# A mixture-of-experts layer: expert rows weighted, gated and added to their residual at eviction, and a combine that only adds two rows

## The chip, the cores and the metric

One core of a Trainium2 chip runs the whole kernel. The metric is the device time of one execution in microseconds; before the change it is 2645.95 us, the median of three runs (2642.81 to 2648.5).

## The reference

The kernel computes one layer of an encoder on 2048 tokens of 1024 features in float32: a mixer sub-layer (RWKV-7 heads and sliding-window attention, then an output projection) and a channel sub-layer, a mixture of 32 experts of which each token uses two. The change lies in the second:

```python
x1 = x + gt1 * mixer(x)                                    # residual after the first sub-layer
h  = rms_norm(x1, norm2_g) * (1 + sc2) + sh2               # what the router and the experts read
grp, grp_gate = top-1 of 4 groups, by softmax              # router, one row per token
top_val, top_idx = lax.top_k(exp_logits[grp], 2)
top_w = softmax(top_val) * grp_gate
y_e = (silu(h @ w1[e]) * (h @ w3[e])) @ w2[e]              # expert e, inner width 512
out = x1 + gt2 * (top_w[0] * y_e0 + top_w[1] * y_e1)
```

`gt2` is one row of 1024 numbers, the same for all tokens. The kernel's `xn2` is x1 divided by its root mean square; `s2` and `b2` hold the scale and shift that make h of it.

## The kernel before, in words

The program has four parts: `pass1` and `pass2` (the mixer, the norm and the router, tile by tile of 128 tokens), `experts` and `combine`. Each part is a block of hand-written programs, one for each engine, that meet through counters (semaphores); no scheduler orders them.

`pass2` leaves x1, xn2 and, by way of a DRAM buffer `gates`, gt2 in DRAM; the weights `top_w` and the chosen experts stay in SBUF. It works in steps in which each engine has named duties (`norm2`, `ss2` and so on).

`experts` first sorts the 4096 pairs of token and expert into *blocks* of 128 rows, four lanes of 32 rows, each lane of one expert. A table of what row holds which token is made on TensorE: for 8 pairs of columns at a time (`COLS_PER_TURN`) DVE writes one-hot matrices and TensorE multiplies them (lines 1800 to 1805 and 2034 to 2044). Here 36 blocks are used, of at most 40 (`NB`). Then all engines loop over the blocks:

- SyncE streams the weights: a lane's expert has three pieces of 2 MB (`wex`, line 1743), two for the up projections and one for the down projection. A load waits until TensorE has counted enough `phases` (its three signals in a block) to free the slot. A lane whose expert stays takes no new load, so loads come in bursts.
- GpSimd (lines 1751 to 1775) gathers the next block's rows of xn2 by an indirect DMA into the one buffer `xg` once TensorE has transposed the last ones (`x_turned`), and scatters the finished rows `ysb` to `y` in DRAM, also by an indirect DMA. A DRAIN stands ahead of each.
- TensorE (lines 1851 to 1868) waits for xT, then does the up matmuls of the first piece and of the second (`up`, line 1833, 128 of 32x32 columns by 512), transposes the first half of h (`turn_h`, line 1840), transposes all of the next block's x (`turn_x`, line 1814, eight transposes into two PSUM banks), waits for the third piece (`weights(2)`: two `value_load`s of line 1824 and two waits), and does the down matmuls (`down`, line 1847) with the second half of h in between.
- ScalarE (lines 1883 to 1892) takes the sigmoid for each half of h (line 1891), the first one after the scatter of the rows before has landed (`y_out`), since h and `ysb` share their place in SBUF; then it scales xT out of PSUM (line 1876).
- DVE (lines 2055 to 2069) multiplies h (lines 2060, 2062), copies its transposes (line 2064) and copies the two halves of y out of PSUM (line 2068).

The scatter is written one block late (a dummy first scatter, the last one behind the loop), and when its loop is done ScalarE also loads the 16 tiles of x1 again.

`combine` loads y by tiles of 128 tokens (1 MB, both rows of a token side by side, line 2084); ScalarE multiplies the first row by its weight (line 2111); DVE multiplies the second by its weight and adds, multiplies by gt2 and adds x1 (lines 2096, 2098, 2103); ScalarE stores. Four buffers go round.

The order that matters on TensorE is written out by hand:

```python
                    turn_h(0)
                    turn_x(b + 1)
                    weights(2)
                    pe.wait_ge(S["hT"], 2 * b + 1)
                    pe.wait_ge(S["y_read"], b + 1)
                    down(0, 0)
                    turn_h(1)
                    down(0, 1)
                    pe.wait_ge(S["hT"], 2 * b + 2)
                    down(1, 0)
                    down(1, 1).then_inc(S["phases"], 1)
```

## Time and profile before

| what | value |
|---|---|
| runs, us | 2642.81, 2645.95, 2648.5 |
| the profiled execution's own time, us | 2643.21 |
| its span, us | 2641.4 |
| mean granted clock of TensorE | 0.958 |
| TensorE busy | 2384.7 us, 90% |
| DVE busy | 1095.7 us, 41% |
| ScalarE busy | 761.1 us, 29% |
| GpSimd busy | 389.9 us, 15% |
| read and written in HBM | 367.43 and 87.56 MB, 172 GB/s |

The profile is one execution; its times count from the start of the span. PE is TensorE's matmuls, PEld its weight loads, PEldq and the other names in q an engine's sequencer, POOL GpSimd, SP SyncE. A row of the timeline is a run of like instructions; what stands in brackets behind it is the idle time of that engine just before, and who ended it. The mixer and the router take the first 1620 us, the sorting of the pairs the next 59 (TensorE's first up matmul is at 1679.21), the blocks run to 2553, the combine to the end. Shares over the whole span say little about one of these stretches, so the rows below are cut by stretch.

### The profile page before, as it was taken

The page shows a single profiled execution, that of the slowest core. Times are in us where ns is not written, and L with a number is a line of the kernel's source. Part 1 is how long each engine was busy: PE and PEld are TensorE (multiplying, and loading weights), DVE is VectorE, ACT ScalarE, POOL GpSimd, SP SyncE. Part 2 cuts the span into 40 slices and gives each one's busy share as a digit, 9 for nine tenths or more (in the row PEclk, how much of TensorE's full clock was granted, in tenths as well). Part 3 has the DMA queues.
Part 4 walks back from the last instruction along what each step waited for, and adds up shares of the span by engine and source line. Part 5 has one row for each costly group of instructions (what it writes and reads, how often), then busy time and mean ns, then how long its engine had stood idle before and what let it go on. Part 6 is the DMA issues. An engine that isn't in the chain of part 4 may idle for free. (4 is left out here: it accounts for less than half of the span.)

```text
span 2641.4 us, 67871 instructions
## 1 busy us (share of the span) xinstructions
PE 2384.7 (90%) x27948; PEld 1456.3 (55%) x27949; DVE 1095.7 (41%) x2600; ACT 761.1 (29%) x1879; POOL 389.9 (15%) x481
## 2 busy tenths in 40 slices
PE   6999999999996899999999997899999999999960
PEld 4787787877875667777776764332333323332220
DVE  1456565565654355555656556011111111111118
ACT  1444535445352123232232321121122212221212
POOL 1111211212111122121212210010110101100000
PEclk8999999999997899999999998799999999999985
DMA  9021211212118422222222222934545596999958
GB/s 342 19 87 49 97 49 69 77 49 97 49 71 330 167 94 90 106 90 106 74 97 91 91 74 89 419 148 192 209 142 231 200 363 247 387 387 388 391 217 365
DMA packets 54246, 451.84 MB, mean 171 GB/s; under 512 B 7884, under 2 KB 8944, under 8 KB 32528
## 3 DMA queue, kind: packets, MB, share of 16 engines
q1 hardware_dynamic: 37656, 391.25, 37.9%
q0 software_dynamic: 10656, 38.80, 3.8%
q10 hardware_dynamic: 5720, 18.66, 1.8%
q8 instruction: 167, 2.74, 0.4%
q14 instruction: 47, 0.39, 0.0%
HBM read 367.43 MB, written 87.56 MB: 172 GB/s over the span
## 5 line engine op out<-in xcount | busy, mean ns | idle before, releaser
L1833 PE MATMUL ps<-arena 128*32 128x512 f32 x4608 | 510.4, 600 | 26.4 <-DMA arena<-wex 26.4
L453 PE MATMUL ps<-arena 128*128 128x128 f32 x3072 | 354.8, 276 | 14.7 <-ACT arena L599 14.7
L453 PEld LDWEIGHTS ps<-arena 128*128 128x128 f32 x3072 | 349.3, 193 | 27.3 <-ACT arena L599 24.5
L1833 PEld LDWEIGHTS ps<-arena 128*32 128x32 f32 x4608 | 149.9, 111 | 379.9 <-issue 364.7
L1127 PE MATMUL ps<-arena 64*64 64x64 f32 x8704 | 298.0, 221 | 30.0 <-ACT arena L1362 9.5
L1127 PEld LDWEIGHTS ps<-arena 64*64 64x64 f32 x8704 | 276.9, 136 | 61.0 <-issue 60.3
L1847 PE MATMUL ps<-arena 128*32 128x512 f32 x2304 | 265.3, 601 | 8.9 <-DMA arena<-wex 7.9
L1272 PE MATMUL ps<-arena 128*128 128x512 f32 x480 | 222.0, 605 | 0.0
L2060 DVE TENSOR_TENSOR arena<-arena,ps 128x256 f32<-128x256 f32 x72 | 29.9, 415 | 462.3 <-ACT arena L1891 462.3
L468 PE MATMUL ps<-arena 128*128 128x512 f32 (+1 forms) x512 | 213.9, 555 | 0.0
L1891 ACT ACT_TABLE_LOAD x36 | 46.2, 1283 | 581.6 <-PE ps L1833 581.6
L1847 PEld LDWEIGHTS ps<-arena 128*32 128x32 f32 x2304 | 68.3, 110 | 153.0 <-issue 147.5
L761 DVE SCALAR_TENSOR_TENSOR arena<-arena 128x128 f32<-128x128 f32 (+1 forms) x224 | 64.5, 347 | 204.9 <-POOL arena L724 204.9
L1272 PEld LDWEIGHTS ps<-arena 128*128 128x128 f32 x480 | 85.9, 189 | 91.9 <-issue 88.8
L1876 ACT ACTIVATE arena<-ps,arena 128x128 f32<-128x128 f32 x296 | 107.5, 468 | 97.8 <-PE ps L1814 97.8
L1362 ACT ACTIVATE arena<-ps 128x512 f32<-128x512 f32 (+1 forms) x160 | 89.1, 557 | 160.0 <-PE ps L1127 158.8
L468 PEld LDWEIGHTS ps<-arena 128*128 128x128 f32 x512 | 91.0, 190 | 73.0 <-issue 73.0
L1477 DVE TENSOR_TENSOR arena<-ps,arena 128x256 f32<-128x256 f32 x160 | 68.1, 426 | 141.4 <-PE ps L1127 139.2
L724 POOL TENSOR_TENSOR arena<-arena 128x512 f32<-128x512 f32 x64 | 59.7, 933 | 427.6 <-ACT arena L615 318.3
L2068 DVE COPY arena<-ps 128x512 f32<-128x512 f32 x72 | 46.4, 686 | 176.7 <-PE ps L1847 176.7
L1433 POOL TENSOR_TENSOR arena<-arena 128x256 f32<-128x256 f32 x32 | 23.4, 730 | 500.0 <-DVE arena L1469 500.0
L1425 POOL TENSOR_TENSOR arena<-arena 128x512 f32<-128x512 f32 x64 | 81.2, 1281 | 0.0
(350 smaller groups left out, 2871.9 us busy)
## 6 DMA issues: line engine op xcount, KB each, us to landing
arena<-wex SPq DMA_DIRECT2D x105, 2048.0 KB
mid<-arena SPq DMA_DIRECT2D x16, 2568.0 KB, 8.5
arena<-mid SPq DMA_DIRECT2D x16, 2568.0 KB, 9.8
arena<-ada SPq DMA_DIRECT2D x12, 2048.0 KB, 9.4
arena<-y SPq DMA_DIRECT2D x16, 1024.0 KB, 7.5
arena<-x SPq DMA_DIRECT2D x31, 512.0 KB, 5.8
arena<-x ACTq DMA_DIRECT2D x17, 512.0 KB, 10.3
arena<-w_in SPq DMA_DIRECT2D x4, 2048.0 KB, 39.5
```

The source lines that it names most:

```text
L453: mm = pe.matmul(bank[name][:, at:at + P], V["w_in"][g][:, kk, at:at + P], V["hT"][:, kk, :], start=(kk == 0), stop=(kk == KD - 1))
L468: mm = pe.matmul(bank[name][:, 0:w], V["hT"][:, kk, :], V["w_in"][g][:, kk, :], start=(kk == 0), stop=(kk == KD - 1))
L724: pool.tensor_tensor(V["delta"][0:m, 0:c1 - c0, :], raw[0:m, c0:c1, 0:P], raw[0:m, c0:c1, 1:P + 1], ALU.subtract).then_inc(S["delta"], 1)
L761: i = dve.scalar_tensor_tensor(V["f"][b][0:m, c, :], V["delta"][0:m, c - c0, :], col("mix")[0:m, c:c + 1], V["raw_v"][0:m, c, 1:P + 1], AL ...
L1127: mm = pe.matmul(bank[name][rows, at + CHUNK * i:at + CHUNK * i + CHUNK], lhs(rows, h), rhs(rows, h), start=True, stop=True)
L1272: mm = pe.matmul(bank[name][:, :], W["yT"][:, kk, :], W["w_out"][:, kk, 512 * n0:512 * n0 + 512], start=(kk == 0), stop=(kk == KD - 1))
L1362: B.free(act.activation(XX[:, g, o:, :], split(bank[f"X{g}"][:, 256 * o:], 2 - o), ACT.Copy), f"X{g}")
L1425: pool.tensor_tensor(ET[l], MT[:, :, 0:CHUNK], level[:, l:l + 1, :].to_broadcast([P, H, CHUNK]), ALU.mult).then_inc(S["et"], 1)
L1477: B.free(dve.tensor_tensor(Z[:, 4 * g:4 * g + 4, :], split(bank[f"Z{g}"][:, 0:256], 4), k("ident64").unsqueeze(1).to_broadcast([P, 4, CHUN ...
L1833: mm = pe.matmul(bank[("HA", "HB")[g]][rows[j], :], xT[:, kk, rows[j]], slot[j][:, at:at + 2 * FH], start=(kk == 0), stop=(kk == KD - 1))
L1847: mm = pe.matmul(bank[f"Y{n0}"][rows[j], :], hT[:, c, rows[j]], slot[j][:, at:at + 512], start=(c == 0), stop=(c == 3))
L1876: a = act.activation(xT[:, c, :], bank[f"X{c // 4}"][:, P * (c % 4):P * (c % 4) + P], ACT.Identity, scale=V["s2"][:, c:c + 1], bias=V["b2" ...
```

## The change

It moves the end of the sum into the loop over blocks.

- Each expert row's h is multiplied by the row's weight, its y by gt2, and half of its token's x1 is added before the scatter; the combine adds the two rows of a token. x1 is not read again: a row's x1 is the gathered xn2 row times its root mean square, and a table holds half of that factor for each row. `pass2` writes the factor (`res_w`) on GpSimd.
- The table matmul makes three tables (token, weight, residual factor), four columns at a time.
- GpSimd's `keep` turns the gathered row into the kept residual, in two buffers that take turns (`rows1` and the place of `gt2`); gt2 itself goes to two PSUM banks, G0 and G1. GpSimd now waits in the loop until its scatter has landed.
- Since G0 and G1 take two banks, x's transposes have one bank left: TensorE transposes x in two halves, the second one after ScalarE has read the first.
- h's buffer is no longer the scatter's source: ScalarE's first sigmoid waits for DVE (`y_done`) instead of the scatter (`y_out`).
- GpSimd and DVE unroll their loops by two, for the two buffers. TensorE's loop stays at one block a turn, with a semaphore instruction (`passed`) behind each wait for weights and for xT.
- The combine loads 2 MB at a time into places of their own, DVE adds, ScalarE stores. `gates` is gone, and the kernel asks for a DMA scratch of 8192 bytes.

```diff
-COLS_PER_TURN = 8
+COLS_PER_TURN = 4
...
+                pool.drain()
+                pool.tensor_tensor(V["res_w"][:, bass.ds(2 * t, 1)], W["ms2"], W["rs2"], ALU.mult).then_inc(S["res_w"], 1)
...
+def by_twos(eng, nblk, step):
...
+    with eng.Fori(0, NB // 2) as u:
+        for i in range(2):
+            with eng.If(2 * u + i < nblk):
+                step(2 * u + i, i)
...
-    bank = dict(zip(("HA", "HB", "HT", "X0", "X1", "Y0", "Y1"), ps))
+    bank = dict(zip(("HA", "HB", "HT", "X", "G0", "Y0", "G1", "Y1"), ps))
...
+            def keep(b, n):
+                pool.wait_ge(S["x_turned"], 2 * b + 2)
+                pool.tensor_copy(W["res_now"], W["row_res"][:, bass.ds(b, 1)])
+                pool.drain()
+                pool.tensor_scalar(kept[n % 2], W["xg"], W["res_now"][:, 0:1], None, ALU.mult).then_inc(S["kept"], 1)
+                pool.drain()
...
-                    pool.wait_ge(S["x_turned"], b + 1)
-                    gather(b + 1)
-                    scatter(b)
-            scatter(nblk)
+            def rows_of(b, n):
+                keep(b + 1, n + 1)
+                gather(b + 2)
+                scatter(b, n)
+                pool.wait_ge(S["y_out"], b * 16 + 16)
+                pool.sem_inc(S["passed"], 1)
...
+            by_twos(pool, nblk, rows_of)
...
-                    mm = pe.matmul(ps[5][:, 0:NB + 1], W["lo_hot"][u % 2][:, i, :], W["hi_hot"][u % 2][:, i, :],
+                    mm = pe.matmul(split(ps[5][:, 0:3 * NB], 3), W["lo_hot"][u % 2][:, i, :], W["hi_hot"][u % 2][:, :, i, :],
...
-            def turn_x(b):
-                pe.wait_ge(S["xg"], 16 * b + 16)
-                for g in range(2):
-                    for i in range(4):
-                        c = 4 * g + i
-                        mm = pe.transpose(bank[f"X{g}"][:, P * i:P * i + P], W["xg"][:, P * c:P * c + P], ident)
+            def turn_x(b, g):
+                if g == 0:
+                    pe.wait_ge(S["xg"], 16 * b + 16)
+                else:
+                    pe.wait_ge(S["xT"], 2 * b + 1)
+                for i in range(4):
+                    c = 4 * g + i
+                    mm = pe.transpose(bank["X"][:, P * i:P * i + P], W["xg"][:, P * c:P * c + P], ident)
                 mm.then_inc(S["x_turned"], 1)
...
                             pe.wait_ge(S[f"piece{r}"], need)
+                        pe.sem_inc(S["passed"], 1)
...
-                    turn_x(b + 1)
+                turn_x(b + 1, 0)
...
+                turn_x(b + 1, 1)
                 pe.wait_ge(S["hT"], 2 * b + 2)
...
-                            act.wait_ge(S["y_out"], b * 16 + 16)
+                            act.wait_ge(S["y_done"], b + 1)
...
-            for t in range(NT):
-                act.dma_start(W["x1"][t], dram["x1"][P * t:P * t + P, :]).then_inc(S[f"x1_in{t // FLIGHT}"], 16)
...
-                        dve.tensor_tensor(h[:, cols], h[:, cols], bank[name][:, FH:], ALU.mult).then_inc(S["h"], 1)
+                    dve.scalar_tensor_tensor(h[:, cols], h[:, cols], W["w_now"][:, 0:1], bank[name][:, FH:], ALU.mult,
+                                             ALU.mult).then_inc(S["h"], 1)
...
+                for n0, cols in enumerate(halves):
+                    down = dve.tensor_copy(W["gated"][:, cols], bank[f"Y{n0}"][:, :])
+                down.then_inc(S["y_read"], 1)
+                dve.drain()
+                for n0, cols in enumerate(halves):
+                    dve.tensor_tensor(W["gated"][:, cols], W["gated"][:, cols], bank[f"G{n0}"][:, :], ALU.mult)
+                dve.drain()
+                dve.wait_ge(S["kept"], b + 1)
+                for cols in halves:
+                    row = dve.tensor_tensor(kept[i][:, cols], kept[i][:, cols], W["gated"][:, cols], ALU.add)
+                row.then_inc(S["y_done"], 1)
...
+            for g in range(NT // 2):
+                sp.dma_start(pairs[:, 2 * g:2 * g + 2, :], dram["y"][4 * P * g:4 * P * g + 4 * P, :].rearrange(
+                    "(a p c) n -> p a (c n)", a=2, c=2)).then_inc(S[f"y_in{g}"], 16)
...
+                dve.tensor_tensor(pairs[:, t, 0:D], pairs[:, t, 0:D], pairs[:, t, D:], ALU.add).then_inc(S["summed"], 1)
```

On TensorE, between the up matmuls and the first down matmuls of a block, the transposes of h (line 1840) and of the next x (line 1814) stood together:

```order
L1840 MATMUL ps<-arena 128x128 [waits s_h]
L1840 MATMUL ps<-arena 128x128
L1810 ISA
L1814 MATMUL ps<-arena 128x128 [waits s_xg]
L1814 MATMUL ps<-arena 128x128 x7
```

Now (lines 1866 and 1841) four transposes of x are left there, the first and three more:

```order
L1866 MATMUL ps<-arena 128x128 [waits s_h]
L1866 MATMUL ps<-arena 128x128
L1836 ISA
L1841 MATMUL ps<-arena 128x128 [waits s_xg]
L1841 MATMUL ps<-arena 128x128 x3
```

In the down matmuls of a block on TensorE (line 1847 before), what stood between them was the second half of h:

```order
L1847 MATMUL ps<-arena 32x512 [waits s_y_read,s_hT,s_piece1]
L1847 MATMUL ps<-arena 32x512 x7
L1838 REGISTER_ALU
L1840 MATMUL ps<-arena 128x128 [waits s_h]
L1840 MATMUL ps<-arena 128x128
L1847 MATMUL ps<-arena 32x512 x8
L1847 MATMUL ps<-arena 32x512 [waits s_hT]
L1847 MATMUL ps<-arena 32x512 x15
```

Now (line 1873) the other four transposes of x stand there too, behind a wait for ScalarE (`xT`) that has come between the two groups of down matmuls:

```order
L1873 MATMUL ps<-arena 32x512 [waits s_piece1,s_y_read,s_hT]
L1873 MATMUL ps<-arena 32x512 x7
L1866 MATMUL ps<-arena 128x128 [waits s_h]
L1866 MATMUL ps<-arena 128x128
L1873 MATMUL ps<-arena 32x512 x8
L1838 ISA
L1841 MATMUL ps<-arena 128x128 [waits s_xT]
L1841 MATMUL ps<-arena 128x128 x3
L1873 MATMUL ps<-arena 32x512 [waits s_hT]
L1873 MATMUL ps<-arena 32x512 x15
```

On GpSimd one turn of the loop was a gather (line 1758) and a scatter (line 1765), each behind a column copy:

```order
L1756 ISA [waits s_x_turned]
L1756 COPY arena<-arena 128x1
L1758 DMA arena<-xn,arena 128x1024
L1763 ISA [waits s_y_read]
L1763 COPY arena<-arena 128x1
L1765 DMA y<-arena 4224x1024
```

Now the pass that keeps the residual (line 1773) stands ahead of the gather, the scatter waits for DVE's sum (`y_done`), and the turn ends with a wait for the scatter's landing (`y_out`):

```order
L1771 ISA [waits s_x_turned]
L1771 COPY arena<-arena 128x1
L1773 TENSOR_SCALAR arena<-arena 128x1024
L1764 ISA
L1764 COPY arena<-arena 128x1
L1766 DMA arena<-xn,arena 128x1024
L1777 REGISTER_ALU
L1778 ISA [waits s_y_done]
L1778 COPY arena<-arena 128x1
L1780 DMA y<-arena 4224x1024
L1795 ISA
L1716 UNCONDITIONAL_BRANCH [waits s_y_out]
```

## Rows read from the trace of the kernel before

**Rows 1.** Windows: stretch, us, busy (PE PEld DVE ACT POOL), PEclk, DMA share, GB/s.
```profile
2200.00:2400.00 200.00, 184.53 (x1644) 59.65 (x1640) 29.81 (x64) 39.81 (x89) 18.72 (x32) 0.98 0.95 379
2560.00:2600.00 40.00, 0.00 (x0) 0.00 (x0) 22.75 (x19) 9.61 (x9) 0.00 (x0) 0.50 1.02 420
```

**Rows 2.** Timeline, a quiet block: start, length (us), engine, line, operation.
```profile
2167.11 13.92 PE L1833 MATMUL ps<-arena 128*32 128x512 f32 x128
...
2179.92 0.42 DVE L2062 TENSOR_TENSOR arena<-arena,ps 128x256 f32<-128x256 f32 x1
...
2180.95 0.44 PE L1840 MATMUL ps<-arena 128*128 128x128 f32 x2
...
2181.23 1.04 PE L1814 MATMUL ps<-arena 128*128 128x128 f32 x8
...
2182.19 1.92 PE L1847 MATMUL ps<-arena 128*32 128x512 f32 x16
...
2184.41 5.36 PE L1847 MATMUL ps<-arena 128*32 128x512 f32 x48
...
2189.59 1.47 PE L1833 MATMUL ps<-arena 128*32 128x512 f32 x12
```

**Rows 3.** Timeline, TensorE, a long block; in brackets idle before and its releaser.
```profile
1784.45 7.05 PE L1833 MATMUL ps<-arena 128*32 128x512 f32 x64
1794.14 8.77 PE L1833 MATMUL ps<-arena 128*32 128x512 f32 x64 [2.64 <-DMA arena<-wex]
...
1805.22 1.92 PE L1847 MATMUL ps<-arena 128*32 128x512 f32 x16 [1.07 <-DMA arena<-wex]
...
1812.62 1.90 PE L1833 MATMUL ps<-arena 128*32 128x512 f32 x16
```

**Rows 4.** Waits, 1700 to 2560 us: us in total, times, longest.
```profile
ACT arena L1891 <- DMA y<-arena: 21.9, 9, 6.4
PE ps L1833 <- DMA arena<-wex: 21.8, 9, 3.7
...
PE ps L1847 <- DMA arena<-wex: 7.9, 6, 2.9
```

**Rows 5.** TensorE's sequencer, lines 1824 and 1862: durations in ns, first and last start.
```profile
L1824 PEldq FUSED_REGOPS  x4: 51/101/151, 2180.5 to 2181.8; - x4
...
L1862 PEldq EVENT_SEMAPHORE  x1: 51/51/51, 2182.1 to 2182.1; - x1
...
L1862 PEldq EVENT_SEMAPHORE  x36: 51/51/51, 1703.5 to 2545.7; - x36
```

**Rows 6.** Timeline of TensorE in the first block.
```profile
1701.86 0.69 PE L1840 MATMUL ps<-arena 128*128 128x128 f32 x2 [5.80 <-DVE arena L2062]
...
1707.12 3.64 PE L1847 MATMUL ps<-arena 128*32 128x512 f32 x16 [2.86 <-DMA arena<-wex]
```

**Rows 7.** Groups by line and form: busy us, mean ns, idle before.
```profile
L1425 POOL TENSOR_TENSOR arena<-arena 128x512 f32<-128x512 f32 x64 | 81.2, 1281 | 0.0
...
L1550 DVE TENSOR_TENSOR arena<-arena 128x512 f32<-128x512 f32 x32 | 22.9, 716 | 2.9
...
L293 POOL MEMSET arena<- 128x1024 f32 x1 | 1.0, 953 | 0.3 <-POOLq L2197 0.3
```

**Rows 8.** By tile (xn, then y) and by line (1764: ns).
```profile
DMA to landing us min/median/max: 4.0/7.1/11.6
...
DMA to landing us min/median/max: 3.3/7.4/17.4
...
L1764 POOLq DRAIN  x37: 327/328/12083, 1675.9 to 2554.9; - x37
```

**Rows 9.** Timeline, the last 90 us.
```profile
2553.50 1.29 DVE L2068 COPY arena<-ps 128x512 f32<-128x512 f32 x2 [4.89 <-PE ps L1847]
...
2564.85 58.29 SPq L2084 DMA_DIRECT2D arena<-y  x16
...
2637.02 1.23 DVE L2103 TENSOR_TENSOR arena<-arena 128x1024 f32<-128x1024 f32 x1
```

More of the change, by code:

```diff
@@ L1562, in ss2 @@
             def ss2(t, b):
+                S.wait(dve, "res_w", t)
                 S.wait(dve, "ss2", t + 1)
@@ L1650 @@
 SLOT = PIECES * PIECE
-FLIGHT = 4
 DUMP = LANES * SLOT - 2 * PIECE
@@ L1819, in _ @@
+            turn_x(0, 0)
+            turn_x(0, 1)
             with pe.Fori(0, NB) as b:
                 with pe.If(b < nblk):
-                    def weights(p):
-                        for r in range(2):
-                            need = pe.value_load(W["need"][0:1, bass.ds(b + (2 * p + r) * NB, 1)], min_val=16,
-                                                 max_val=16 * PIECE_LOADS[r] + 16)
-                            pe.wait_ge(S[f"piece{r}"], need)
-                    def up(p, g, ks):
-                        for kk in ks:
-                            at = PIECE * p + D * (kk % (KD // 2)) + 2 * FH * g
-                            for j in range(LANES):
-                                mm = pe.matmul(bank[("HA", "HB")[g]][rows[j], :], xT[:, kk, rows[j]],
-                                               slot[j][:, at:at + 2 * FH], start=(kk == 0), stop=(kk == KD - 1))
-                        return mm
@@ L2072, in combine @@
+            by_twos(dve, nblk, block_of)
 def combine(nc, S, V, W, dram):
-    buf = [{n: w[:, D * i:D * i + D] for i, n in enumerate(("y0", "y1", "sum", "res"))} for w in W["flight"]]
-    tiles = [(t, t % FLIGHT, t // FLIGHT) for t in range(NT)]
+    pairs = W["pairs"]
     with nc.Block() as block:
```

252 lines of the change are left out of this document (127 added, 125 removed).

## The prediction

> **What bounds the kernel now.** I read the views from the whole to the part: busy time by stretch, the timeline of one block of the expert stage, the waits of that stage, then the last 90 us. By stretch [rows 1], TensorE is full while the experts run (184.53 of 200 us busy at granted clock 0.98, even where the DMA engines are 0.95 busy) and idle in the combine, where the DMA engines carry 420 GB/s. So the expert stage is priced on TensorE and the tail on DMA.
>
> One quiet block [rows 2]: its first up matmul is at 2167.11, the next block's at 2189.59, so 22.48 us, and no row of TensorE in it has an idle mark. It is a chain: 128 up matmuls of 32 columns (2167.11 to 2180.95, 13.84 us, 0.108 each), two transposes of h, eight of the next x, 16 down matmuls, two transposes of h, 48 down matmuls. Whatever is added to this chain is added to the block, 36 times.
>
> Some blocks are longer. In the one of [rows 3] TensorE waits 2.64 us for the second piece of its weights and 1.07 us for the third, and the block takes 28.17 us (1784.45 to 1812.62). All waits of this kind from 1700 to 2560 us are 21.8 us in nine ahead of up matmuls and 7.9 us in six ahead of down matmuls [rows 4]. ScalarE also waits 21.9 us for the scatter of the rows before [rows 4], and TensorE for h behind it; this is the wait that the change removes.
>
> **The change part by part.** The sum is made against the profiled execution: span 2641.4, its own time 2643.21 us; the median of the three runs, 2645.95, is 2.7 us higher.
>
> *TensorE, second half of x.* The last four transposes of x now stand alone between down matmuls. A stretch of transposes costs something to enter and leave: in [rows 2] the 16 down matmuls start at 2182.19 and the next ones at 2184.41; 16 x 0.108 is 1.73, so the two transposes between cost 0.49. Eight transposes take 0.96 (2181.23 to 2182.19), 0.12 each, so entering and leaving is 0.25, and a stretch of four costs 0.73 us.
>
> *TensorE, first half of x.* Four transposes fewer here would give 0.48 back if the next matmul were ready. I think it isn't. Ahead of it, TensorE's sequencer reads two numbers and waits on two counters for the third weight piece. In the quiet block h is ready at 2180.34 (the end of the multiplication of line 2062 [rows 2]); the sequencer's instructions for this run from 2180.5 to 2182.1 [rows 5], and the down matmul starts at 2182.19. In the first block, where h came late (transposes at 1701.86 after 5.80 us of idle [rows 6]), the last of them is at 1703.5 [rows 5], again 1.6 us later. So the sequencer starts this work only when h is there, and the transposes merely hid it. The change adds two semaphore instructions to it, 51 ns each by the nearest row [rows 5] and, I estimate, about as much again between instructions: the down matmuls start 0.1 to 0.2 us later than now, not 0.48 earlier. I take +0.15.
>
> *The other semaphore instructions.* Three more at the block's start and three at its second phase: 0 if queued matmuls cover them, as they cover the same reads now (no idle mark in [rows 2]); if not, 0.1 each at the start, 0.3 a block. I take 0. So a block costs 0.73 + 0.15 = 0.88 us more, bounds 0.25 (0.73 less 0.48) and 1.2; times 36 = +31.7 (9 to 43).
>
> *What the weight waits absorb.* The loads of a longer block are released by TensorE's own phases one block earlier and then run at the DMA engines' pace. So the time that TensorE loses between that release and the third piece is taken from the wait: one block's 0.88 and one more 0.15, 1.03 us, in nine blocks: -9.3. The removed wait of ScalarE gives nothing of its own there: where h comes earlier, the third piece is still on its way (the 1.07 us of [rows 3]).
>
> *GpSimd.* It now turns x rows into kept rows (one 128x1024 pass), then gathers, then scatters. The pass isn't in the trace: at least the 0.95 us of a 128x1024 fill, at most two of the 1.28 us two-operand passes over 512 [rows 7]; I take 2.6, the slower. What hides it is the slack of the next gather. All of x is turned 15.08 + 0.15 us into a block (up to the down matmuls), plus 1.73, 0.49, 1.73 and 0.73 of the pieces above: 19.9. With a column copy and the drains ahead of it, of 0.33 us each [rows 8], the pass ends near 23.7, the gather goes out about 1 us later (estimated from a drain, a copy and its launch) and lands 4.0 to 11.6 us after that [rows 8]: 28.7 to 36.3. TensorE wants it at 23.36 + 13.84 = 37.2. The cover is 8.5 us, in the worst case 0.9. But more of this software DMA now falls into the bursts of weight loads: at most one transfer of 0.5 MB more in each of nine, 1.25 us at 420 GB/s, so 0 to +11; I take +2, since the median landing is 7.1 us.
>
> *DVE and ScalarE.* DVE gets four passes of 512 a block at 0.72 us [rows 7] and a column copy; the sum is done some 4.3 us into the next block, and ScalarE needs the buffer of h at 96/128 of 13.84, 10.4: covered. The routing tables are built in eight turns instead of four, with two more small products and a drain in each: 1 to 3 us more before the first gather, covered by the first block's 2.86 us of waiting for its third piece [rows 6]. Pass 2 gains 16 column products on GpSimd beside its other work: 0; without cover at most a drain and as much again for each, 16 x 0.66 = 10.6.
>
> *The tail.* From DVE's copy behind the last matmul to the first load of y it is now 11.35 us (2553.50 to 2564.85 [rows 9]), and to the end of the span 87.9. New: copies, products and sums 1.29 + 4 x 0.72 = 4.2 us; the scatter goes out near 6, as no gather is under way for its drain to wait on (0.33 us then, up to 12.08 otherwise [rows 8]); with no x1 loads beside it, it lands in 3.3 [rows 8]; GpSimd then leaves its loop: about 11.5, as now. Then 16.8 MB of y and 8.4 MB of output: 25.2 MB at 420 GB/s [rows 1] = 59.9 us, against three DVE passes of 1.2 to 1.3 us a tile now. With 2 us before the first byte and 4 behind the last load (two sums at 1.23 [rows 9], one store of 0.5 MB), both estimates, 77.4 instead of 87.9: -10.5. Bounds: -16.5 without these ends, -3.9 at the 379 GB/s of the weight-bound stretch [rows 1].
>
> *Sum:* +31.7 - 9.3 + 2 - 10.5 = +13.9: 2657.1 for a profiled execution, 2659.9 by the median. I say 2659.
>
> **The rivals.**
> 1. *The sequencer runs ahead.* TensorE's sequencer passes the waiting transposes and reads the numbers for the third piece early; then the 0.48 us come back. For it: no idle mark in a block today. Against it: [rows 5], in the quiet and in the first block. Price: a block +0.25, 36 x 0.25 - 9 x 0.25 = +6.8, tail -10.5: -3.7, 2640 to 2642, which is no change. Chance 0.14.
> The Trainium skill, Perfetto Trace Analysis, section Tensor Engine Instruction, has it that a matmul that waits is pushed into a queue while the sequencer goes on; by that the forecast's 0.88 us a block would be 0.25. The sequencer's rows here speak against it.
> 2. *The weight waits absorb nearly all*, the rival on the other side. If the late blocks are bound by the total of the loads and not by their release, all 29.7 us of [rows 4] can take up extra TensorE time: 31.7 - 29.7 - 10.5 = -8.5, 2635 to 2637. It decides from about 26 us absorbed. For it: 0.95 of DMA share over 200 us [rows 1]. Against it: the waits sit in nine blocks, with quiet ones between that have nothing to absorb. Chance 0.11.
> 3. *GpSimd becomes the bound.* Pass, drains, gather, scatter and a wait for its landing are now one chain per block. If the pass takes 1 us more than 2.6, the gathers that land late (11.6) come after TensorE wants them; 2 us in each of nine blocks: +18 on the forecast, 2677. For it: the drain of up to 12.08 us [rows 8]. Chance 0.10.
> 4. *The tail moves at the 379 GB/s of the weight stretch*: 66.5 us for its 25.2 MB, +6.6 on the forecast, 2666. Against it: 420 in the same stage [rows 1]. Chance 0.05.
> The Trainium skill, DMA: Bandwidth & Descriptors, section Where 436 GB/s comes from, puts transfers between HBM and SBUF at about 358 GB/s per core; by it the 25.2 MB take 70.4 us, and the tail gains nothing. The 420 GB/s of the combine disagree.
>
> **How the numbers follow.** The forecast has 0.60. A measurement of this kernel can tell about 0.2%, 5.3 us, from no change. Slower: 0.55 of the forecast, rival 3 with 0.10, rival 4 with 0.05, 0.02 of rival 1: 0.72. Same: 0.05 of the forecast, 0.07 of rival 1, 0.02 of rival 2: 0.14. Faster: 0.05 of rival 1 (a tail at its best bound), 0.09 of rival 2: 0.14. The range reaches up to rival 3 (2677) and down to the upper half of rival 1 (2641), which leaves out rival 2, the rest of rival 1 and a little above. The forecast's own range is 2648 to 2672.
>
> **What would show it.** Right: a quiet block of 23.3 to 23.5 us; in it an idle mark of TensorE of some 0.4 us between the four transposes and the first down matmul, its sequencer busy there; the four other transposes 0.7 us between the down matmuls around them; fewer or shorter waits for weights; ScalarE no longer waiting for the scatter; the last stretch about 77 us, DMA at 420 GB/s, DVE half idle. A quiet block below 22.9 would make the central step wrong; a wait of TensorE for the gather would speak for rival 3; a tail of more than 84 us would make the gain wrong.

## The result, and the profile after

The changed kernel takes 2664.53 us, the median of four runs (2663.03 to 2669.99), against 2646.63 us of the kernel before, the median of four (2642.81 to 2648.5): a ratio of 1.0073, 95% interval 1.0057 to 1.0089. It is slower by 17.9 us, where the forecast said 13. The profiled execution has a time of 2663.08 us and a span of 2661.3, 19.9 us over that of before. One of the ten executions of the version no_passed below took 6292 us, at a granted clock of 0.457 where its others had 0.957 to 0.965; it stands outside that version's ratio and interval.

Both spans are cut at the same three places, by the timelines: the first up matmul (1679.21 before, 1680.95 after), the end of the last down matmul (2553.43 and 2586.42), and the end.

| stretch, us | before | after | difference | forecast |
|---|---|---|---|---|
| up to the first up matmul | 1679.2 | 1681.0 | +1.7 | 0 |
| loop over 36 blocks | 874.2 | 905.5 | +31.3 | +24.4 |
| tail | 88.0 | 74.8 | -13.1 | -10.5 |
| span | 2641.4 | 2661.3 | +19.9 | +13.9 |

The 1.7 us are nothing to explain: in the kernels below that share the program up to there or nearly so, the first up matmul stands between 1675.6 and 1689.0.

The two windows that answer to [rows 1], of the changed kernel, with the same columns:

```profile
2200.00:2400.00 200.00, 187.92 (x1637) 63.75 (x1634) 53.27 (x106) 41.78 (x92) 44.48 (x48) 0.98 0.84 327
2610.00:2650.00 40.00, 0.00 (x0) 0.00 (x0) 14.16 (x12) 0.00 (x0) 0.00 (x0) 0.50 1.02 422
```

TensorE is still full in the blocks, and the combine moves 422 GB/s, with DVE busy a third of the time. The timeline of a quiet block of the changed kernel, beside [rows 2]:

```profile
2108.88 13.94 PE L1859 MATMUL ps<-arena 128*32 128x512 f32 x128
...
2113.19 1.28 ACT L1931 ACT_TABLE_LOAD   x1 [6.29 <-DVE arena L2125]
...
2120.36 0.48 DVE L2109 SCALAR_TENSOR_TENSOR arena<-arena,ps 128x256 f32<-128x256 f32 x1
...
2122.75 0.44 PE L1866 MATMUL ps<-arena 128*128 128x128 f32 x2
...
2123.03 0.60 PE L1841 MATMUL ps<-arena 128*128 128x128 f32 x4
2123.23 0.42 DVE L2112 COPY arena<-ps 128x256 f32<-128x256 f32 x1 [2.39 <-PE ps L1866]
...
2123.71 1.92 PE L1873 MATMUL ps<-arena 128*32 128x512 f32 x16
...
2125.56 0.44 PE L1866 MATMUL ps<-arena 128*128 128x128 f32 x2
...
2125.93 1.92 PE L1873 MATMUL ps<-arena 128*32 128x512 f32 x16
...
2127.79 0.66 PE L1841 MATMUL ps<-arena 128*128 128x128 f32 x4
...
2128.37 3.64 PE L1873 MATMUL ps<-arena 128*32 128x512 f32 x32
...
2131.94 1.50 PE L1859 MATMUL ps<-arena 128*32 128x512 f32 x12
```

The block takes 23.06 us (2108.88 to 2131.94) instead of 22.48. Read from its start: the first down matmul comes at 14.83, where before it was at 15.08, so 0.25 earlier (0.26 in the mean of the quiet blocks); from there to the end it is 8.23, where before it was 7.40, so 0.83 later (0.84 in the mean). The second part holds the four transposes between the down matmuls: from 2125.93 to 2128.37 are 2.44 us, less 16 x 0.108 leaves 0.71. The other 0.12 us (0.13 in the mean of the quiet blocks) lie at the very end, where the 32 down matmuls that start at 2128.37 need 3.45 us and the next up matmul starts after 3.57.

The first part shows what I had not seen coming. ScalarE's load of its sigmoid table stands at 2113.19, long before the up matmuls end. In the kernel before it stood behind the wait for them:

```profile
2177.72 1.28 ACT L1891 ACT_TABLE_LOAD   x1 [15.00 <-PE ps L1833]
```

So h is now ready at 2120.84 (the end of line 2109), 1.9 us before the transposes of h can run; before it was 0.6. TensorE's sequencer, in the views of its lines 1849 and 1852 over this stretch (durations in ns, first and last start), begins right then and is done as the transposes start (2122.75):

```profile
L1849 PEldq FUSED_REGOPS  x4: 46/98/151, 2121.0 to 2122.4; - x4
...
L1852 PEldq EVENT_SEMAPHORE  x2: 51/51/51, 2121.8 to 2122.7; - x2
```

What the first down matmul waits for is now DVE's copy of the transposes (line 2112, to 2123.65).

The waits of the changed kernel from 1700 to 2575 us (us in total, times, longest):

```profile
ACT L1931 <- DVE arena L2125: 220.1, 35, 6.3
...
PE ps L1873 <- DMA arena<-wex: 17.2, 4, 11.1
PE ps L1859 <- issue: 13.8, 7, 3.2
PE ps L1873 <- issue: 13.4, 5, 3.9
PE ps L1859 <- DMA arena<-wex: 10.2, 4, 4.0
```

No wait for the scatter is left on ScalarE: it waits 220.1 us for DVE, early in the block, where nobody waits for it. TensorE's waits ahead of up and down matmuls are 54.6 us in all (the rows marked issue are of the same places; what released them isn't told), 11.1 of them in the first block. Before they were 29.7 us for weights [rows 4] and 16.5 for h, from the same view of 1700 to 2560 us:

```profile
PE ps L1840 <- DVE arena L2062: 16.5, 7, 5.8
```

They have not become shorter. One long block, to be set beside [rows 3]:

```profile
1788.15 7.07 PE L1859 MATMUL ps<-arena 128*32 128x512 f32 x64
1797.13 7.07 PE L1859 MATMUL ps<-arena 128*32 128x512 f32 x64 [1.90 <-issue]
1804.13 0.44 PE L1866 MATMUL ps<-arena 128*128 128x128 f32 x2
1804.41 0.60 PE L1841 MATMUL ps<-arena 128*128 128x128 f32 x4
1808.23 3.56 PE L1873 MATMUL ps<-arena 128*32 128x512 f32 x16 [3.22 <-issue]
1811.72 0.44 PE L1866 MATMUL ps<-arena 128*128 128x128 f32 x2
...
1818.11 2.35 PE L1859 MATMUL ps<-arena 128*32 128x512 f32 x20
```

TensorE waits 1.90 us ahead of the second piece and 3.22 us ahead of the third. Below, a pair is such a long block and the block ahead of it. From the start of the block before (1765.07) to the third piece it is 43.16 us, and it was 43.25: so far the wait has absorbed what TensorE lost, as forecast. But the 16 down matmuls behind that wait take 3.49 us up to the next transposes (1808.23 to 1811.72) instead of 1.85 in the quiet block (2123.71 to 2125.56), and the block's rest takes 9.89 us instead of 8.24. The granted clock of these stretches, by windows of the changed kernel:

```profile
1808.00:1812.00 4.00, 3.77 (x18) 0.89 (x18) 0.00 (x0) 0.00 (x0) 0.00 (x0) 0.57 0.00 0
1794.00:1804.00 10.00, 8.10 (x76) 2.55 (x68) 0.90 (x2) 0.39 (x1) 1.00 (x1) 1.00 1.03 435
```

and of the kernel before:

```profile
1794.00:1803.00 9.00, 8.86 (x65) 2.57 (x66) 0.84 (x2) 1.69 (x3) 0.00 (x0) 0.81 1.03 435
```

0.57 from 1808 to 1812 says that TensorE ran mostly at its lower level, 1.2 GHz, and it had waited 3.22 us just before. In the kernel before it also had such a stretch in this block, but behind the wait for the second piece (2.64 us): the 64 up matmuls took 8.77 us instead of 7.05 [rows 3], at a mean of 0.81, and the wait for the third piece that followed took that up. The wait has moved to the place behind which nothing absorbs the slow clock. Beside the first block it is so in 4, 7, 13 and 18 (9.8 to 10.7 us from the first down matmul to the end, behind waits of 3.2 to 3.9 us), where before only block 13 had much of it (8.09). Block 28 is long there too (10.68, before 9.36), but for another reason: its down matmuls run at full speed, and 2.38 us of it (1.53 before) are a wait for the next block's weights:

```profile
2399.55 1.92 PE L1873 MATMUL ps<-arena 128*32 128x512 f32 x16 [1.53 <-DMA arena<-wex]
...
2410.23 3.64 PE L1859 MATMUL ps<-arena 128*32 128x512 f32 x32 [2.38 <-DMA arena<-wex]
```

The length of the wait alone doesn't decide: in the version one_stretch below, a wait of 2.86 us in block 4 was followed by down matmuls at the lower clock (9.12 us to the end), one of 3.00 us in block 13 by down matmuls at full speed (7.51).

Six blocks in which weights stream, but for which TensorE doesn't wait (19, 22, 25, 26, 30 and 31), are longer than a quiet block by 0.2 to 0.3 us each: their first down matmul comes at 15.04 to 15.12, as one or both reads of TensorE's sequencer last longer there. In block 25 they take 0.75 and 0.85 us instead of 0.30, and down matmuls wait for them:

```profile
L1849 PEldq TENSOR_LOAD <-arena x2: 750/798/846, 2320.8 to 2322.2; - x2
```

The tail, beside [rows 9]:

```profile
2586.49 1.29 DVE L2117 COPY arena<-ps 128x512 f32<-128x512 f32 x2 [5.62 <-PE ps L1873]
...
2598.50 15.89 SPq L2139 DMA_DIRECT2D arena<-y  x8
...
2654.64 2.36 DVE L2149 TENSOR_TENSOR arena<-arena 128x1024 f32<-128x1024 f32 x2 [4.87 <-DMA arena<-y]
```

From the copy to the first load of y it is 12.0 us, and from there to the end of the span 62.8 us: 25.2 MB at 422 GB/s are 59.7 of them.

### The profile page after: what moved, and what is told of

Same layout as the page of the kernel before. It is cut to its first block and busy times, and to the rows that moved or that the text cites. A ratio compares the mean times of both kernels' runs of the same rounds, so it can differ in the third digit from the quotient of the medians.

```text
span 2661.3 us, 68766 instructions
## 1 busy us (share of the span) xinstructions
PE 2402.7 (90%) x27948; PEld 1473.5 (55%) x27949; DVE 1166.1 (44%) x2780; ACT 746.4 (28%) x1864; POOL 509.1 (19%) x571
## 5 line engine op out<-in xcount | busy, mean ns | idle before, releaser
L1859 PE MATMUL ps<-arena 128*32 128x512 f32 x4608 | 512.3, 601 | 25.3 <-issue 13.8
L1859 PEld LDWEIGHTS ps<-arena 128*32 128x32 f32 x4608 | 176.4, 111 | 358.5 <-issue 358.5
L1873 PE MATMUL ps<-arena 128*32 128x512 f32 x2304 | 278.0, 612 | 34.3 <-DMA arena<-wex 17.2
L1873 PEld LDWEIGHTS ps<-arena 128*32 128x32 f32 x2304 | 66.0, 111 | 165.3 <-issue 155.3
L724 POOL TENSOR_TENSOR arena<-arena 128x512 f32<-128x512 f32 x64 | 59.6, 932 | 428.4 <-ACT arena L615 317.4
L468 PEld LDWEIGHTS ps<-arena 128*128 128x128 f32 x512 | 91.6, 191 | 74.1 <-issue 74.1
L1931 ACT ACTIVATE arena<-ps 128x256 f32<-128x256 f32 x72 | 27.6, 384 | 326.9 <-PE ps L1859 326.9
L1430 POOL TENSOR_TENSOR arena<-arena 128x256 f32<-128x256 f32 x32 | 23.3, 729 | 493.7 <-DVE arena L1468 493.7
L2112 DVE COPY arena<-ps 128x256 f32<-128x256 f32 x72 | 30.6, 425 | 179.5 <-PE ps L1866 179.5
```

Source lines behind the costliest of these rows:

```text
L468: mm = pe.matmul(bank[name][:, 0:w], V["hT"][:, kk, :], V["w_in"][g][:, kk, :], start=(kk == 0), stop=(kk == KD - 1))
L724: pool.tensor_tensor(V["delta"][0:m, 0:c1 - c0, :], raw[0:m, c0:c1, 0:P], raw[0:m, c0:c1, 1:P + 1], ALU.subtract).then_inc(S["delta"], 1)
L1859: mm = pe.matmul(bank[("HA", "HB")[g]][rows[j], :], xT[:, kk, rows[j]], slot[j][:, at:at + 2 * FH], start=(kk == 0), stop=(kk == KD - 1))
L1873: mm = pe.matmul(bank[f"Y{n0}"][rows[j], :], hT[:, c, rows[j]], slot[j][:, at:at + 512], start=(c == 0), stop=(c == 3))
```

## The experiments

Each is compared with runs of the kernel before on the same chip. The last columns are read from each kernel's timeline.

| kernel | median us | ratio to before, interval | quiet block | its first down matmul | from there to its end | loop | tail |
|---|---|---|---|---|---|---|---|
| before | 2646.6 | | 22.48 | 15.09 | 7.40 | 874.2 | 88.0 |
| the change | 2664.5 | 1.0073 (1.0057 to 1.0089) | 23.07 | 14.83 | 8.24 | 905.5 | 74.8 |
| one_stretch | 2641.4 | 0.9979 (0.9966 to 0.9991) | 22.63 | 15.11 | 7.51 | 883.2 | 74.2 |
| late_table | 2678.7 | 1.0114 (1.0096 to 1.0132) | 23.65 | 15.41 | 8.24 | 919.0 | 75.1 |
| no_passed | 2657.1 | 1.0036 (1.0023 to 1.005) | 22.97 | 14.85 | 8.12 | 899.2 | 75.0 |
| before_early_table | 2654.9 | 1.003 (1.0019 to 1.0042) | 22.48 | 15.09 | 7.40 | 882.3 | 88.3 |
| one_stretch_no_passed | 2637.7 | 0.9965 (0.9952 to 0.9978) | 22.48 | 15.09 | 7.40 | 880.9 | 74.1 |
| busy_at_third_piece | 2700.5 | 1.0208 (1.0188 to 1.0228) | 24.03 | 15.81 | 8.23 | 937.0 | 75.1 |
| quarter_scatter | 2688.1 | 1.0166 (1.0144 to 1.0188) | 23.07 | 14.83 | 8.24 | 893.3 | 74.2 |
| one_stretch_busy | 2668.0 | 1.0087 (1.0068 to 1.0106) | 22.98 | 15.58 | 7.40 | 915.4 | 74.1 |
| busy_in_slack | 2638.3 | 0.997 (0.996 to 0.998) | 22.48 | 15.09 | 7.40 | 877.8 | 74.0 |
| double_add | 2637.3 | 0.9972 (0.9957 to 0.9987) | 22.48 | 15.09 | 7.40 | 875.1 | 74.0 |

one_stretch_no_passed and double_add have the same loop, and their two traces differ by 5.8 us in it, all of it in the first block and the long ones. So a quiet block can be read to 0.02 us from one trace, the sum over the first and the long ones only to some 6.

### one_stretch: the split undone

```diff
-                    mm = pe.transpose(bank["X"][:, P * i:P * i + P], W["xg"][:, P * c:P * c + P], ident)
+                    mm = pe.transpose(bank[("X", "HA")[g]][:, P * i:P * i + P], W["xg"][:, P * c:P * c + P], ident)
...
                 turn_x(b + 1, 0)
+                turn_x(b + 1, 1)
                 weights(2)
...
-                turn_x(b + 1, 1)
                 pe.wait_ge(S["hT"], 2 * b + 2)
```

The wait for xT stands once, at the block's start, for both halves, since the first up matmuls write HA again; the second wait goes, with the semaphore instruction behind it.

> All eight transposes of x again in one stretch, the second half written to the bank HA, which is free once the first half of h is made. Theory A (the split costs TensorE 0.71 us a block, the four transposes less ahead of the down matmuls gave 0.26 back, and the wait reads at the block's start cost 0.13): the quiet block goes from 23.07 to 22.6 us, so 36 x 0.43 = 15.5 us less, and the long blocks lose some of their slow-clock stretches: 2640 to 2649 us. Rival B (the loop is longer because GpSimd's pass, drain and scatter chain comes late, not because of TensorE's own work): the quiet block stays near 23.07, and only long blocks change: 2655 to 2664.

Measured: 2641.43 us, 23 less than the change. A quiet block of it:

```profile
2098.99 13.94 PE L1857 MATMUL ps<-arena 128*32 128x512 f32 x128
...
2113.14 1.04 PE L1839 MATMUL ps<-arena 128*128 128x128 f32 x8
...
2114.10 1.92 PE L1871 MATMUL ps<-arena 128*32 128x512 f32 x16
...
2121.61 1.92 PE L1857 MATMUL ps<-arena 128*32 128x512 f32 x16
```

22.62 us. The eight transposes are back to 0.96 us (2113.14 to 2114.10), and nothing is waited for behind them. The quiet blocks give 36 x 0.44 = 15.8 of the 22.2 us that the loop loses, the long ones the rest. Theory A holds, B falls.

### late_table: the table load back behind the up matmuls

```diff
-                            act.wait_ge(S["up"], b + 1)
-                            act.wait_ge(S["y_done"], b + 1)
+                            act.wait_ge(S["y_done"], b + 1)
+                            act.wait_ge(S["up"], b + 1)
```

In the change and here the table load takes the wait written last, the sigmoid the other one. In the kernel before it was the other way round: the wait for the scatter was written last, and the table load took the one for the up matmuls. So the order alone doesn't tell which wait a table load takes; the trace does.

> The change with ScalarE's two waits in the other order, so that its table load of 1.28 us comes after the wait for the up matmuls again, as in the kernel before. Theory A (TensorE's sequencer reads the numbers for the third weight piece only once h is ready, and the early table load is what made h ready early enough): the first down matmul of a quiet block starts 15.1 to 15.3 us into it instead of 14.83, the block takes 23.4 instead of 23.07, the kernel 2672 to 2678 us. Rival C (the sequencer is ahead anyway): down matmuls at 14.83 to 14.9, block 23.1, 2664.

Measured: 2678.73 us; the first down matmul at 15.41, the block 23.65, each a little above what theory A gave.

```profile
2114.27 13.94 PE L1859 MATMUL ps<-arena 128*32 128x512 f32 x128
...
2124.88 1.28 ACT L1931 ACT_TABLE_LOAD   x1 [12.58 <-PE ps L1859]
...
2127.09 0.48 DVE L2109 SCALAR_TENSOR_TENSOR arena<-arena,ps 128x256 f32<-128x256 f32 x1
...
2129.68 1.92 PE L1873 MATMUL ps<-arena 128*32 128x512 f32 x16 [0.66 <-DMA arena<-wex]
```

h is ready at 2127.57, and the down matmul starts 2.11 us later, at 15.41 of the block (2114.27). The transposes and DVE's copy behind them end at 2129.04, 0.64 us before the down matmul, so it isn't they that end last, as in the change; it is the sequencer's reads, as the prediction had it, and they cost 0.32 us against the kernel before, not 0.15. The second of its two waits for the third piece is also the last thing ahead of the down matmul:

```profile
L1852 PEldq EVENT_SEMAPHORE  x2: 51/51/51, 2128.5 to 2129.4; - x2
```

Rival C falls. The same four transposes fewer thus cost 0.32 us a block or give 0.26 back, by the place of a load of 1.28 us on another engine.

The Trainium skill, ScalarE: Activation LUTs, section What ACT_TABLE_LOAD costs, gives about 1283 ns for the load itself, and the trace agrees with 1.28 us. What it costs this kernel is decided by its place: 0.58 us a quiet block (23.65 less 23.07).

### no_passed: TensorE without its added semaphore instructions

```diff
                         pe.wait_ge(S[f"piece{r}"], need)
-                        pe.sem_inc(S["passed"], 1)
...
                 pe.wait_ge(S["xT"], 2 * b + 1)
-                pe.sem_inc(S["passed"], 1)
...
                 pe.wait_ge(S["xT"], 2 * b + 2)
-                pe.sem_inc(S["passed"], 1)
```

> The change without TensorE's eight semaphore instructions a block behind its waits. Theory A (they lengthen the sequencer's work at the block's start, where the queued matmuls run out): the gap of 0.13 us at the block's start goes, the quiet block 22.94, 36 x 0.13 = 4.7 us less, 2660. Rival D (they are covered, and the 0.13 comes from something else there): 23.07 and 2664.5, no difference.

Measured: 2657.1 us, the quiet block 22.97: 0.10 of the 0.13 us at the block's end are gone. 36 x 0.10 is 3.6 us; the loop has become 6.3 shorter and the median 7.4, which the spread of the long blocks can hold. They are not covered, rival D falls.

### before_early_table: the kernel before with an early table load

```diff
-                            act.wait_ge(S["up"], b + 1)
-                            act.wait_ge(S["y_out"], b * 16 + 16)
+                            act.wait_ge(S["y_out"], b * 16 + 16)
+                            act.sem_inc(S["passed"], 1)
+                            act.wait_ge(S["up"], b + 1)
```

> The kernel before with ScalarE's waits in the other order: the wait for the scatter and the table load ahead of the wait for the up matmuls. Theory A (in the kernel before, eight transposes cover the sequencer's work): h is ready 1.2 us earlier, the quiet block stays at 22.48 us, 2644 to 2648 us. Rival E (an early h is worth 0.26 us a block there too): 22.22, 2637.

Measured: 2654.94 us, and neither theory's time. The quiet block stays at 22.48, so rival E falls and A is right on that; the loop is 8.0 us longer. In the long block that answers to [rows 3]:

```profile
1788.30 7.05 PE L1833 MATMUL ps<-arena 128*32 128x512 f32 x64
...
1807.84 0.44 PE L1840 MATMUL ps<-arena 128*128 128x128 f32 x2 [1.24 <-DVE arena L2063]
...
1809.61 1.92 PE L1847 MATMUL ps<-arena 128*32 128x512 f32 x16 [0.46 <-issue]
```

The table load now stands behind the wait for the scatter, so where the scatter lands late, its 1.28 us come after that and h is late: transposes at 19.54 of the block instead of 18.39, the first down matmul at 21.31 instead of 20.77. In the kernel before, the two had run side by side. Part of the 8.0 us is TensorE's clock again: in blocks 7, 13 and 28 the time from the first down matmul to the end is 8.7 to 9.1 us, at a granted clock of 0.57 to 0.64 over its first 4 us. The cover that I gave the removed wait, the third piece, is thin: the 1.07 us of [rows 3] are all of it.

### one_stretch_no_passed: both

The two edits above together.

> Both edits together: one stretch of eight transposes of x (second half in HA), and no semaphore instructions of TensorE behind its waits. Theory A (the two costs stand side by side in a block): quiet block 22.63 less 0.10, so 22.5 us as in the kernel before; 36 x 0.10 = 3.6 us less than one_stretch, 2636 to 2639. Rival (in one_stretch the eight transposes already cover the sequencer's instructions, and the start of the block is not bound by them): 2641.

Measured: 2637.73 us, 0.9965 of the kernel before, and a quiet block of 22.48 us as before. It is the version that beats both, by 9 and by 27 us. In the loop this trace is still 6.7 us longer than the kernel before, all in the first block and the long ones; the trace of double_add, with the same loop, is 0.9 us longer, so that what is left of it can't be told from the spread.

### busy_at_third_piece: the clock kept up

```diff
+                now = pe.value_load(W["need"][0:1, bass.ds(b + 4 * NB, 1)], min_val=16, max_val=16 * PIECE_LOADS[0] + 16)
+                ago = pe.value_load(W["need"][0:1, bass.ds(b + 4 * NB - 1, 1)], min_val=16, max_val=16 * PIECE_LOADS[0] + 16)
                 weights(1)
...
+                with pe.If(ago + 40 < now):
+                    pe.wait_ge(S["y_read"], b + 1)
+                    idle_products(pe, bank["Y0"], ident, 7)
                 weights(2)
```

> The change with seven idle 128x512 matmuls (some 3 us) ahead of the wait for the third piece, only in blocks for which two or more lanes change their expert (TensorE reads two counts of the table of needed loads and branches); their result is overwritten. Theory A (after 3 us or more of waiting for the third piece TensorE's clock is at 1.2 GHz, and the down matmuls behind it pay for that: blocks 4, 7, 13 and 18 take 9.8 to 10.7 us from the first down matmul to their end instead of 8.24): these four blocks take 8.3 to 8.5 there, 1.5 to 2.3 less each, some 7 us in all; the added reads and the branch cost 0 to 0.2 us a block: 2657 to 2665. Rival G (the down matmuls are slow there because parts of the third piece are still on their way): these blocks stay at 9.7 to 10.7, and the kernel is 0 to 7 us slower.

Measured: 2700.51 us, 35 over the upper number of A, for two mis-sized costs of the experiment itself: the two reads between the up matmuls cost 0.96 us in each quiet block (24.03 less 23.07), and seven products take 6.1 us, not 3, since each is two passes of 0.43. Its question is answered nevertheless. Block 4 of it:

```profile
1793.22 7.07 PE L1859 MATMUL ps<-arena 128*32 128x512 f32 x64
...
1808.81 6.17 PE L360 MATMUL ps<-arena 128*128 128x512 f32 x14
1814.91 1.92 PE L1873 MATMUL ps<-arena 128*32 128x512 f32 x16
...
1823.15 7.07 PE L1859 MATMUL ps<-arena 128*32 128x512 f32 x64
```

Behind the idle matmuls the third piece is there, the down matmuls run at full speed, and from the first of them to the end it is 8.24 us (1814.91 to 1823.15); it is 8.2 to 8.3 in blocks 7, 13 and 18 too, where the change has 9.8 to 10.7. Since the weights had also arrived by then, this kernel alone doesn't refute G; the granted clock of 0.57 in the change does, with TensorE busy 3.77 of those 4 us, as late weights would leave it idle, not slow. So does busy_in_slack below, where the down matmuls of block 4 start behind a wait for the third piece and run at full speed.

### quarter_scatter: a quarter of the scatter's bytes

```diff
-                pool.indirect_dma_start(dram["y"], bass.IndirectOffsetOnAxis(ap=W["idx_y"], axis=0), kept[n],
+                pool.indirect_dma_start(dram["y"].rearrange("a (c n) -> (a c) n", c=4), bass.IndirectOffsetOnAxis(ap=W["idx_y"], axis=0), kept[n][:, 0:D // 4],
```

> The change with a scatter of 256 instead of 1024 columns of each row (three quarters of each result row are left out; y is filled with zeros in the second pass, which may add some us there). Theory A (in the bursts of loads the scatter, which now goes out later in the block, takes DMA time from the weights): from the start of the block before to the third piece, the pairs that end in blocks 24, 28 and 33 take 43 to 44 us instead of 45.97, 44.37 and 44.94, and the other long pairs 0.5 to 1 us less than now; quiet blocks stay at 23.07. The loop from the first up matmul to the last down matmul: 897 to 902 instead of 905.5 us. Rival H (these pairs are late for another reason: the release of the slots or the gather): the pairs within 0.4 us of now, loop 904 to 906.

Measured: filling y with zeros puts the first up matmul at 1717.7, so only the loop counts: 893.3 us, 12.2 less, and below the 897 to 902 of theory A. From the start of the block before to the third piece, all eight pairs are shorter (block of the third piece: the change, this kernel): 4: 43.16, 42.34; 7: 43.68, 42.39; 13: 42.02, 41.13; 18: 42.97, 42.17; 24: 45.97, 44.65; 28: 44.37, 42.68; 29: 53.87, 50.71; 33: 44.94, 44.23. That is 10.7 us; quiet blocks are the same, and the reads in the six blocks named above are back at 0.30 to 0.53 us. Of the three pairs that I named, two stay a little above my 44 and one goes below my 43. Rival H falls: the scatter's bytes do stand in the way of the weights. In the pairs that end in 24, 28 and 33 they do so at a worse time than in the kernel before: there the scatter of the block before went out 2.8 us into it and landed by 10.2 to 10.5, at the beginning of the burst; in the change it waits for DVE's sum and, in its drain (5.2 us in the median, up to 11.3), for the gather, goes out at 10.4 to 10.6 and lands at 21.7 to 22.5. But the late scatter explains at most part of what these pairs lost. Against the kernel before (43.26 and 43.27), pairs 24 and 33 are 2.7 and 1.7 us longer in the change, still 1.4 and 1.0 with a quarter of the scatter's bytes, and 1.4 and 1.3 in one_stretch_no_passed (44.61 and 44.59), where the scatter of the block before lands at 10.0 to 10.1 again. What the rest is, no run shows.

### one_stretch_busy

one_stretch_no_passed with the edit of busy_at_third_piece.

> one_stretch_no_passed with the idle matmuls of busy_at_third_piece. Theory A: quiet block 22.5 to 22.7 (the reads and the branch), the long blocks 7.4 to 7.6 from the first down matmul to the end instead of up to 9.8: 1.6 us less in three or four blocks, 2632 to 2640. Rival G: no gain in the long blocks, 2637 to 2645.

Measured: 2667.97 us. From the first down matmul to the end it is 7.40 to 7.58 us in every block but the first; the reads cost 0.50 us a block and seven products more than the wait they fill. A miss by the same two sizes.

### busy_in_slack: fewer products, and the read where it is covered

```diff
-                weights(2)
+                now, ago = (pe.value_load(W["need"][0:1, bass.ds(b + 4 * NB - i, 1)], min_val=16,
+                                          max_val=16 * PIECE_LOADS[0] + 16) for i in range(2))
+                with pe.If(ago + 40 < now):
+                    pe.wait_ge(S["y_read"], b + 1)
+                    idle_products(pe, bank["Y0"], ident, 2)
+                pe.wait_ge(S["piece0"], now)
...
```

> one_stretch_no_passed with two idle 128x512 matmuls (each shows as two of 0.43 us, so 1.7 us) ahead of the wait for the third piece, only in blocks for which two or more lanes change their expert; the one number that has to be read for it is read behind the transposes, where the sequencer has about 1 us to spare, not between the up matmuls. Theory A (the long blocks 0, 7, 13 and 28, which now take 9.0 to 9.8 us from the first down matmul, come back to 7.4, and the read is covered): quiet block 22.5 to 22.6, 5 to 8 us less in the long ones, 2630 to 2637. Rival (the read and the branch aren't covered): 0.3 to 0.5 us a block more, 11 to 18 us, 2643 to 2650.

Measured: 2638.3 us, the quiet block 22.48 to 22.57, so the read is covered. In the long block 4:

```profile
1809.45 1.88 PE L360 MATMUL ps<-arena 128*128 128x512 f32 x4
1812.40 1.92 PE L1870 MATMUL ps<-arena 128*32 128x512 f32 x16 [1.07 <-DMA arena<-wex]
```

TensorE still waits 1.07 us for the third piece behind the idle matmuls, and the down matmuls run at full speed: 7.40 to the end in blocks 4, 7, 13 and 18. Behind the first block every down matmul runs at full speed: the 9.29 us of block 28 are 7.40, 1.71 of waiting for the next block's weights and a little more, and the expectation was wrong to put this block's length down to the clock. one_stretch_no_passed has down matmuls at the lower clock in 7 and 13 (8.99 and 9.03); but double_add, with the same loop and no idle matmuls, has them in 4 alone (8.99), so that comparison is weak. The two products also end after the piece has come in blocks 18, 24 and 33 (the first down matmul 0.7 to 1.2 us later than in one_stretch_no_passed). The total stays where it was: a gain can't be told from the spread, and what is left of the clock's cost in the faster loop is open.

### double_add: a second pass of DVE in the combine

```diff
+                dve.tensor_tensor(pairs[:, t, D:], pairs[:, t, D:], pairs[:, t, D:], ALU.add)
```

> one_stretch_no_passed with a second, useless DVE pass on each tile of the combine (the second row is added to itself after its use). Theory A (the new tail is bound by DMA at 420 GB/s, and DVE is half idle in it): from the last down matmul to the end 74.1 us become 75.3 to 76.6, only what stands behind the last load, 2639 to 2640. Rival (DVE's passes set the pace of the tail): 16 x 1.2 = 19 us more, 2657.

Measured: 2637.34 us, tail 74.0, not even the 1 to 2 us that theory A allowed for what stands behind the last load. In a window of its combine DVE is busy 26.74 of 40 us, and the bytes move as fast as without:

```profile
2580.00:2620.00 40.00, 0.00 (x0) 0.00 (x0) 26.74 (x24) 0.00 (x0) 0.00 (x0) 0.50 1.02 425
```

The new tail is bound by DMA.

## Why the prediction came out as it did

Slower was right. The sum was off by 6 us in the profiled execution, and that it wasn't more is partly luck, because terms of it were wrong in both directions: the quiet blocks cost 10.7 us less than forecast, the long ones 17.5 more, the tail 2.6 less; the 1.7 us ahead of the loop were not forecast.

- *Second half of x*, 0.73 us a block: measured 0.71. Undoing the split (one_stretch) confirms it.
- *First half of x*, +0.15: this step failed; it is -0.26. The mechanism was as described, as late_table shows, and then dearer than forecast (+0.32). But the step took for granted that h is ready when it was ready before. The change replaced a wait on ScalarE; the prediction priced the wait and didn't look at which instruction carries which wait afterwards. The table load went ahead of the up matmuls with it, h came 1.3 us earlier in the block, and the sequencer's reads went under the up matmuls.
- *The other semaphore instructions*, 0: failed by 0.13 us a block, within its bound of 0.3 (no_passed gives 0.10 back). The queued matmuls don't cover them. A quiet block so costs +0.58 instead of +0.88 and the 36 of them 21.0 instead of 31.7 us.
- *What the weight waits absorb*, -9.3: this step failed, the long blocks added 10.2 us beyond the quiet blocks' share. That time lost ahead of the third piece is absorbed is right in pairs like 3 and 4 (43.16 against 43.25). What was missing is that TensorE's clock falls in a longer wait at that place and the down matmuls behind it take longer (1.65 us in block 4; gone in busy_at_third_piece), and that the blocks in which weights stream grow themselves. Blocks 4, 7, 13 and 18 make 4.6 of the 10.2 us, blocks 19 to 33 6.8, the first and the last two -1.1. Of the 6.8, 1.5 are the longer reads of six blocks; the rest is longer waiting for weights, in which the late scatter has a share (quarter_scatter) and the cause of the remainder stays open.
- *GpSimd*: the pass takes 2.84 us (2.6 was taken), and TensorE never waits for a gather in the loop of the changed kernel. The +2 us for more software DMA in the bursts was too small, by what blocks 19 to 33 show; by how much isn't settled to the us, as one trace tells the long blocks to some 6.
- *The tail*, -10.5: measured -13.1. The rate was right (422 GB/s) and so is what bounds it (double_add); the ends were mis-sized, 3 us behind the 59.7 us of transfers instead of 6. The Trainium skill's 358 GB/s per core between HBM and SBUF (DMA: Bandwidth & Descriptors, section Where 436 GB/s comes from) is again not what this core shows: 422 to 425 GB/s, loads and stores together. The Trainium skill has that figure there as one core's half of 716 GB/s; here one core runs alone.

Of the rivals, the first said that the 0.48 us come back; 0.26 did, for another reason than the one that it gave: the sequencer still starts its reads only when h is there (h at 2120.84, its reads of the third piece from 2121.0). The second, that the waits take nearly all, is refuted by a loop 31.3 us longer. The third and fourth did not happen.

Of the signs that were named, the quiet block of 23.07 us lies between the two marks: below the 23.3 to 23.5 that would have been right, above the 22.9 that would have refuted the central step. The idle mark ahead of the first down matmul is missing in the change and stands in late_table (0.66 us). The four other transposes, ScalarE free of the scatter and the tail at the DMA engines' pace came as described; fewer or shorter waits for weights did not.

## What to carry to other kernels

When a wait is replaced, look at which instruction carries the new one: a table load that moved from behind a wait to ahead of it was worth 0.58 us in a quiet block here, as much as the whole change cost one. Time lost ahead of a transfer was absorbed by the wait for it, but where a wait grows, ask what the clock does to the work behind it, and whether anything absorbs that. Before a stage is split for want of a buffer, look for a buffer that is idle at that moment: the bank HA was free, and using it turned a loss of 0.7% into a gain of 0.35% with one more edit.

## What the runs showed of the hardware

- After a wait of 3.22 us TensorE ran 16 down matmuls in 3.49 us instead of 1.85, at a granted clock of 0.57 over the stretch, so mostly at 1.2 of its 2.4 GHz; after 1.07 us of waiting behind idle matmuls it ran them at full speed.
- Two reads of a number by TensorE's sequencer between two phases of matmuls cost 0.96 us a block (0.50 in the version without the added semaphore instructions); one such read behind eight transposes cost nothing in most blocks.
- A read of a number from SBUF by TensorE's sequencer lasted 0.30 us in the median, but up to 1.34 in the changed kernel while weights and the scatter were moving, and at most 0.53 with a quarter of the scatter's bytes.
- A DRAIN on GpSimd ahead of a scatter lasted 5.2 us in the median and up to 11.3. In block 24 it ended at 2292.88, as the gather before it landed at 2292.80.
